# Recurrence: the inverse's two product families stream all 64 moving columns instead of 32

### Which function is being tuned?

```python
def _wkv_scan(S0, decay, k, v, kk, a, r, reverse):
    def step(S, inp):
        w_t, k_t, v_t, kk_t, a_t = inp[:5]
        sa = jnp.einsum('bhvk,bhk->bhv', S, -kk_t)
        S = (S * w_t[:, :, None, :] + sa[..., None] * (kk_t * a_t)[:, :, None, :]
             + v_t[..., None] * k_t[:, :, None, :])
        y = jnp.einsum('bhvk,bhk->bhv', S, inp[5]) if len(inp) == 6 else None
        return S, y
    ...
for d, rev in enumerate((False, True)):
    S_ctx, yc = _wkv_scan(S0, decay_c, k_c, vc, kkc, a_c, rc, rev)
    _, y = _wkv_scan(S_ctx, decay, k_d, v, kk, a_d, r, rev)
    wkv = wkv + y
```

### What does the change do?

The products for the update of `ti` and `tt` stream the whole 64-column square of the moving operand, where they streamed only the 32 columns whose result is used, and fill 64 columns of the PSUM bank for each square. VectorE picks the used half out when it reads the bank. The number of matmuls, the stationary operands, the order of the work and the waits stay.

```diff
-def in_blocks(a, lv):
-
-    return a.rearrange("q (n c) -> q n c", c=lv)
-
-
-def inverse_tensor(L, B, d, hh, lv):
+def inverse_tensor(L, B, hh):
...
     for tt in range(TT):
         for p in range(2):
-            last = L.eng.matmul(in_blocks(ps[64 * p:64 * p + 64, 32 * tt:32 * tt + 32], lv), square(B.tt, hh, tt, p),
-                                side_of(square(B.x, hh, tt, p), lv, d), start=True, stop=True)
+            last = L.eng.matmul(ps[64 * p:64 * p + 64, tt * CH:(tt + 1) * CH], square(B.tt, hh, tt, p), square(B.x, hh, tt, p),
+                                start=True, stop=True)
...
-def transposed_tensor(L, B, d, hh, lv):
+def transposed_tensor(L, B, hh):
...
-            last = L.eng.matmul(in_blocks(ps[64 * p:64 * p + 64, 32 * tt:32 * tt + 32], lv), square(B.x, hh, tt, p),
-                                side_of(square(B.tt, hh, tt, p), lv, 1 - d), start=True, stop=True)
+            last = L.eng.matmul(ps[64 * p:64 * p + 64, tt * CH:(tt + 1) * CH], square(B.x, hh, tt, p), square(B.tt, hh, tt, p),
+                                start=True, stop=True)
...
                 o = side_of(dst[:, TT * CH * hh:TT * CH * (hh + 1)], lv, side)
-                e.tensor_tensor(o, o, in_blocks(ps[:, 0:192], lv), ALU.subtract).then_inc(L.bank_free, 1)
+                e.tensor_tensor(o, o, side_of(ps[:, 0:TT * CH], lv, side), ALU.subtract).then_inc(L.bank_free, 1)
```

More of the change, by code:

```diff
@@ L3203, in unit_tensor @@
             if lv != LEVELS[-1]:
-                inverse[hh].append(inverse_tensor(L, B, u.d, hh, lv))
-            inverse[hh].append(transposed_tensor(L, B, u.d, hh, lv))
+                inverse[hh].append(inverse_tensor(L, B, hh))
+            inverse[hh].append(transposed_tensor(L, B, hh))
         if lv == LEVELS[0]:
```

### What does the profiler show before the change?

How to read it: one execution, slowest core, us unless ns; L and a number is a source line. 1 busy time by engine, 2 the same in 40 slices (tenths; PEclk the granted TensorE clock), 3 DMA queues, 4 the chain that set the end, 5 groups by cost and what they waited for, 6 DMA issues and landing times.

```text
span 4084.1 us, 84008 instructions
## 1 busy us (share of the span) xinstructions
PE 3623.9 (89%) x37130; PEld 2703.6 (66%) x37130; DVE 1591.4 (39%) x2806; ACT 1017.5 (25%) x1590; POOL 1062.1 (26%) x696
## 2 busy tenths in 40 slices
PE   8996798788969899989999989859999999989997
PEld 3453477532327677768888745448888888867885
DVE  3255542311127755333333420224454454523333
ACT  2042232211123244231111121322222322223221
POOL 0002341111132100032222210044455444424441
PEclk9997899789979899989999999979899899989998
DMA  4207052279951000211111223310000000011221
GB/s 171 93 32 305 30 216 115 86 283 370 359 220 47 32 1 1 94 52 63 62 63 63 73 93 124 144 62 3 13 14 14 13 14 14 4 63 72 94 103 42
DMA packets 64600, 379.35 MB, mean 93 GB/s; under 512 B 12906, under 2 KB 12906, under 8 KB 26352
## 3 DMA queue, kind: packets, MB, share of 16 engines
q1 hardware_dynamic: 40032, 291.52, 18.4%
q0 software_dynamic: 20608, 68.82, 4.4%
q10 hardware_dynamic: 3600, 13.63, 0.9%
HBM read 380.21 MB, written 44.04 MB: 104 GB/s over the span
## 4 chain that ended last, share of the span: by engine, by line
PE 77%; DVE 6%; DMA 6%; POOL 4%; ACT 3%; issue 2%; SPq 0%; DVEq 0%; ACTq 0%; POOLq 0%
PE psum L462 21%; PE psum L474 10%; PE psum L475 10%; PE psum L476 10%; PE psum L750 4%; DMA arena<-in_wall 3%; PE psum L2096 3%; PE psum L2832 2%; PE psum L2819 2%; PE psum L769 2%; PE psum L2123 1%; DMA ring<-in_wall 1%; PE psum L648 1%; PE psum L2797 1%; PE psum L3121 1%
## 5 line engine op out<-in xcount | busy, mean ns | idle before, releaser
L462 PE MATMUL psum<-arena 64*64 64x64 f32 (+4 forms) x14024 | 655.0, 241 | 57.7 <-POOL arena L3055 23.3
L462 PEld LDWEIGHTS psum<-arena 64*64 64x64 f32 (+2 forms) x14024 | 531.4, 145 | 151.1 <-issue 111.0
L492 POOL TENSOR_TENSOR ring_low<-ring,slab_high 128x2048 fp32r<-128x2048 f32 x66 | 303.8, 4618 | 650.0 <-ACT slab_high L485 649.8
L474 PE MATMUL psum<-h_high,slab_high 128*128 128x512 f32 (+1 forms) x1056 | 378.6, 359 | 17.0 <-DVE h_low L512 10.6
L475 PE MATMUL psum<-h_low,slab_high 128*128 128x512 f32 (+1 forms) x1056 | 376.9, 357 | 0.0
L476 PE MATMUL psum<-h_high,ring_low 128*128 128x512 f32 (+1 forms) x1056 | 376.6, 357 | 0.0
L462 PE MATMUL psum<-arena,ring 128*128 128x512 f32 (+3 forms) x992 | 370.6, 534 | 1.8 <-DVEq L1269 1.0
L462 PEld LDWEIGHTS psum<-arena,ring 128*128 128x128 f32 (+2 forms) x992 | 184.8, 187 | 185.5 <-issue 175.0
L474 PEld LDWEIGHTS psum<-h_high,slab_high 128*128 128x128 f32 x1056 | 201.5, 191 | 52.3 <-issue 10.7
L941 DVE TENSOR_TENSOR arena<-arena,psum 128x512 f32<-128x512 f32 x66 | 39.5, 599 | 487.2 <-PE psum L476 483.1
L3299 DVE TENSOR_TENSOR arena<-psum,arena 128x384 f32<-128x384 f32 (+1 forms) x320 | 166.9, 528 | 144.5 <-PE psum L462 127.4
(11 more groups left out here) (433 smaller groups left out, 6287.2 us busy)
## 6 DMA issues: line engine op xcount, KB each, us to landing
ring<-in_wall SPq DMA_DIRECT2D x181, 1024.0 KB, 4.9
arena<-in_wall SPq DMA_DIRECT2D x96, 1024.0 KB, 12.6
moe_rows<-arena POOLq DMA_DIRECT2D x2, 6144.0 KB, 67.6
arena<-moe_rows ACTq DMA_DIRECT2D x24, 512.0 KB
moe_out<-arena POOLq DMA_DIRECT2D x24, 512.0 KB, 9.1
arena<-spill POOLq DMA_DIRECT2D x8, 1024.0 KB, 5.2
spill<-arena POOLq DMA_DIRECT2D x2, 3072.0 KB, 17.6
filters<-arena POOLq DMA_DIRECT2D x2, 2048.0 KB, 6.6
```

The lines of the kernel that those rows point to most:

```text
L462: last = L.eng.matmul(out, a, b, start=(i == 0), stop=(i == len(pairs) - 1))
L474: L.eng.matmul(out, a_hi, b_hi, start=(i == 0), stop=False)
L492: L.eng.tensor_tensor(m.low[:, n % SLOTS, :], m.ring[:, n % SLOTS, :], m.high_of(n).bitcast(F32), ALU.subtract).then_inc(m.sem("slab_split ...
```

### How long did it take before?

| what | before |
|---|---|
| median of 3 runs | 4057.51 us (4052.91 to 4066.07) |
| profiled execution: time, span | 4085.95 us, 4084.1 us |
| mean granted TensorE clock | 0.923 |
| PE busy in the span | 3623.9 us (89%) |
| DVE busy in the span | 1591.4 us (39%) |
| share of the chain that ended last: PE L2832, PE L2819 | 2%, 2% |
| L2819 matmuls, 64x32: records, min/median/max | 3072, 192/219/292 ns |
| L2832 matmuls, 64x32: records, min/median/max | 3840, 192/219/293 ns |
| L3354 subtraction, 128x192: count, min/median/max | 288, 353/354/356 ns |

### What happened to the run time?

The edit hardly moved the run time (-0.3%).

| | before | after |
|---|---|---|
| median of 12 runs each | 4062.41 us (4052.91 to 4069.47) | 4049.82 us (4045.32 to 4063.3) |
| ratio after / before | | 0.997, 95% interval 0.9957 to 0.9982 |
| profiled execution, span | 4084.1 us | 4047.8 us |
| mean granted clock, profiled execution | 0.923 | 0.937 |

The kernel became about 12.6 us faster: a small gain, but the interval leaves out 1. The forecast had been no difference.

What follows compares the result with a forecast made beforehand. The prediction took TensorE to set the pace while the inverse is built. With at most 4.3 us added, nothing for VectorE and nothing removed, it forecast no measurable difference: 4060 us, from 4047 to 4073.

Steps and rivals of the forecast that it cites:

- TensorE doesn't pay for the other 32 columns: Building the inverse: products with 64 moving columns run at the pace of 32, 0.015 us more per bank.
- The term of 4.3 us: Update products of the inverse: 288 banks at 0.015 us more each, 4.3 us at the very most, half likelier.
- VectorE pays nothing for the spaced read: Subtractions after the update products: as many elements as before, from columns lying apart in PSUM, nothing added.
- the clock: Recurrence: fuller columns keep the array busier and might lose 0.04 of granted clock, kernel about 4092 us; slower by over 0.3%: 0.12.
- nothing is removed from the path: Update products: the moving operand becomes contiguous, but 64-column rows show no gain from that, so nothing is saved.
- 34 us for 0.04 of it in the recurrence: Recurrence of 856 us: losing 0.04 of its granted clock would cost 34 us.
- faster by over 0.3%: Whole kernel: the outcome of a gain beyond 0.3%, given a chance of 0.07.

### Why no difference was predicted and the kernel became 0.3% faster

**Right: TensorE doesn't pay for the other 32 columns.** The forecast said that a bank of 12 products takes as long with 64 moving columns as with 32, and put the extra at 4.3 us at most. At full clock a bank took 0.70 us with 32 columns before and 0.70 us with 64 after; with 16 columns, tried by itself, 0.70 us as well. The term of 4.3 us measured nothing. The Trainium skill states the like in TensorEngine Tiling (Array Packing), section Instruction Overhead: a matmul with one column takes as long as one with 60. The trace agrees up to 64 columns for these 64x64 squares.

**Right: VectorE pays nothing for the spaced read.** Its 288 subtractions took 354 ns in the median before and after, and spaced operands with dense PSUM gave the same gain (ratio 0.9971) as the change (0.997).

**Wrong: the clock.** The forecast held that nothing is removed from the path, and named the clock only as a way to a slower kernel: full columns keep the array busier, and so might cost granted clock. That step failed in its sign, and a gain in clock had no term in the sum. More streamed columns kept the clock up, and this is the main cause of the outcome: the mean granted clock of the whole kernel rose from 0.9319 (23 runs) to 0.9352 (12 runs). Among the 23 runs of the kernel before, 0.009 of mean clock went with 31 us, so 0.0033 are worth about 11 us, an estimate, against 12.6 us measured (11.6 us from the median of those 23).

The clock has two levels here, 1.2 and 2.4 GHz; at the low one a bank takes 1.28 us instead of 0.70, and one with 64 columns 1.30. Fifteen times in each execution TensorE waits 1.15 us for VectorE and then streams update banks, those of the products that the change widens. In the two profiles of the kernel before the clock fell in these banks, or right behind them, at 11 of 30 such places. In three profiles with 64 columns in one or both families it fell at none of 45. In one of the falls TensorE's records show it busy almost without a break (18.85 of 20 us), but at the same place the kernel before kept full clock in its second profile (18.07 of 20 us), so no single pair of stretches shows the cause; the counts do.

Runs that varied the columns bear it out. With 64 columns in the old spaced layout the kernel took 4050.56 us against 4061.37; with 64 in one family alone 4053.26; with 16 in both, 4152.14, with a clock of 0.87 in the recurrence and 21 falls at the update banks. Time went down as columns went up, against what the work alone would give.

The Trainium skill, TensorE: Matmul & The Clock Gate, section Part 1: The HAM clock gate, says that the array is throttled by default and that activity releases it, and its table has an effective clock of 1.2 GHz cold and 2.4 GHz warm. These runs agree in sign, as more streamed columns went with more granted clock, and in the levels, as the lowest windows of the recurrence read 0.50 and the highest 1.00.

**The size.** The forecast priced the clock at 34 us for 0.04 of it in the recurrence, taken over the whole length. The profiles show 32 us for 0.06 and, with 16 columns, 87 us for 0.13 (912 - 825): 5 to 7 us for each 0.01, where the forecast had 8.5. At half the clock a bank takes 1.8 times as long (1.28 against 0.70 us), not twice, and some of the recurrence is waits; how much each accounts for wasn't measured. The typical kernel before doesn't lose 0.06: its first profiled execution, at 4085.95 us, was slower than all 23 later runs of the same kernel, and another execution had 0.99 and 825 us. That first profile also fell 5 times in stretches that the change leaves alone, where the second didn't fall. The update banks spent 44 and 17 us at the low level in the two, and a bank there loses 0.58 of its 1.28 us, so about 14 us on average: an estimate from two executions, near the median gain of 12.6 us. How often the clock falls varies from run to run: the kernel before spread over 31 us in 23 runs.

The time, 4049.82 us, did lie between the forecast's 4047 and 4073. That is luck, as those bounds came from the spread of three runs and not from any gain; faster by over 0.3% had been given a chance of 0.07.

**What could have been read beforehand.** The windows already showed stretches of the recurrence at 0.81 to 0.84 with TensorE busy over nine tenths. Such a stretch asks for a reason, and 6 of the 11 falls in that trace came with the half-filled products. With the two findings together (full columns cost nothing; the clock isn't full here though the engine is busy) faster was at least as likely as slower, bounded by the 44 us spent at the low level there: about 20 us by the loss per bank, an estimate.

Open is whether it's the columns themselves that matter or the cells in which they meet weights, as no run took those apart, and why some places fall in one execution and not in the next.

### What carries over to other kernels?

Where small matmuls are paced by something other than their columns, dropping unused columns saves nothing and can cost clock: read the granted clock of that stretch before trimming, and don't take a high busy share for full clock. Here streaming columns whose result nobody reads held the clock up at no cost. And compare a stage's clock in more than one profiled execution before the gap between two traces is believed: here they showed 36 us, where the medians moved by 12.6. Counting where the clock falls, and which instructions run there, told the change's part from chance when the stage's average couldn't.

### What did the runs show of the hardware that was not expected?

- Halving the moving columns of 288 of the recurrence's banks, from 32 to 16, made the kernel 2.4% slower at the same number of instructions: the granted clock of the recurrence fell to 0.87.
- A bank of 24 records took 0.70 us with 16, 32 and 64 columns at full clock and 1.28 us with 16 and 32 at the low level (1.30 us with 64, half of 2.61). The pace of these 64x64 products thus gets slower with the array's clock (1.28 / 0.70 = 1.8), but hardly with more columns.
- The clock fell while TensorE was busy for 18.85 of 20 us, after one wait of 1.15 us. In another execution of the same kernel it stayed full at that place.
- After such waits the clock fell at 11 of 30 places where products of 32 columns followed, and at none of 45 where at least one of the two families had 64.
